# Recurrence chunks: small products over four 64x64 tiles of the array, transposes as 128x128 instructions

## What was changed

Values by token are stacked on the partitions by the parity `p` of their chunk (chunk `e = 2i + p`) instead of by head. The products that go between the two layouts (`ba_of`, `ka_of`, `l_of`, `ry_of`, `gh_of`) read one half of the partitions and write another, in the order `TILES`, so all four 64x64 tiles of the array are used in turn. The turns of a, b, v and k become `pe.transpose` of 128x128 against a 128x128 identity that is loaded with the masks; v moves from `l_and_v` to stand beside k. `w_of`, `d_of`, `mv_of` and `az_of` keep their products and order. The results of `ry_of` and `gh_of` lie by parity in two banks, so their four copies per unit become eight of half the size, in which VectorE and ScalarE take the two banks in opposite order. Other hunks only change index helpers, semaphore counts and the list of carried tensors.

```diff
+        TILES = ((0, 0), (1, 1), (0, 1), (1, 0))
...
+        def at(u, c, p, i, kind):
+            return pp[heads[c], u, 2 + p, (kind * half + i) * RC:(kind * half + i + 1) * RC]
+        def part(u, p, kind):
+            return pp[:, u, 2 + p, kind * half * RC:(kind + 1) * half * RC].rearrange("p (i t) -> p i t", i=half)
...
                 def ba_of(n):
                     s = n % SLOTS
                     pe.wait_ge(loaded[s], 48 * (n // SLOTS + 1))
-                    for c, e in wide:
-                        h = heads[c]
-                        mm = pe.matmul(two(n % 2, 0)[h, e], bk(s)[h, 0, tok[e]], ar(s)[h, :, tok[e]], start=True, stop=True)
+                    for i in range(half):
+                        for c, p in TILES:
+                            h, own = heads[c], tok[2 * i + p]
+                            mm = pe.matmul(two(n % 2, 0)[heads[p], chunk(c, i)], bk(s)[h, 0, own], ar(s)[h, :, own],
+                                           start=True, stop=True)
                     mm.then_inc(ba_done, 1)
...
-                    for c, e, which in split:
-                        h = heads[c]
-                        if which == 0:
-                            mm = pe.matmul(one(u, 2)[h, e], ar(s)[h, 0, tok[e]], bk(s)[h, 0, tok[e]], start=True, stop=True)
-                        else:
-                            mm = pe.matmul(one(u, 3)[h, e], vT(s)[h, tok[e]], eye[h, :], start=True, stop=True)
+                    for i in range(half):
+                        for c, p in TILES:
+                            h, own = heads[c], tok[2 * i + p]
+                            mm = pe.matmul(pp[heads[p], u, 2 + c, i * RC:(i + 1) * RC], ar(s)[h, 0, own], bk(s)[h, 0, own],
+                                           start=True, stop=True)
                     mm.then_inc(lv_done, 1)
+
+                def turn(u, bank, rows):
+                    for i in range(half):
+                        mm = pe.transpose(pp[:, u, bank, i * P:(i + 1) * P], rows[:, i * P:(i + 1) * P], ident[:])
+                    return mm
 
                 def a_and_b(n):
                     u, s = n % 2, n % SLOTS
                     pe.wait_ge(ka_masked, n + 1)
-                    for c, e, which in split:
-                        h = heads[c]
-                        src = (bk(s) if which else ar(s))[h, 0, tok[e]]
-                        mm = pe.matmul(one(u, which)[h, e], src, eye[h, :], start=True, stop=True)
-                    mm.then_inc(ab_done, 1)
-
-                def k_of(n):
-                    pe.wait_ge(v_copied, n + 1)
-                    for c, e in narrow:
-                        h = heads[c]
-                        mm = pe.matmul(one(n % 2, 3)[h, e], bk(n % SLOTS)[h, 1, tok[e]], eye[h, :], start=True, stop=True)
-                    mm.then_inc(k_done, 1)
+                    turn(u, 0, ar(s)[:, 0, :])
+                    turn(u, 1, bk(s)[:, 0, :]).then_inc(ab_done, 1)
+
+                def v_and_k(n):
+                    u, s = n % 2, n % SLOTS
+                    pe.wait_ge(x_steps, n + 1)
+                    turn(u, 2, vT(s))
+                    turn(u, 3, bk(s)[:, 1, :]).then_inc(k_done, 1)
...
                 def ry_of(n):
                     u, s = n % 2, n % SLOTS
                     pe.wait_ge(az_copied, n + 1)
-                    for c, e, which in split:
-                        h = heads[c]
-                        if which == 0:
-                            mm = pe.matmul(one(u, 2)[h, e], az[h, u, e, 0, :], ba[h, s, e, 1, :], start=True, stop=True)
-                        else:
-                            pe.matmul(one(u, 3)[h, e], az[h, u, e, 1, :], ba[h, s, e, 1, :], start=True, stop=False)
-                            mm = pe.matmul(one(u, 3)[h, e], rows[h, u, V_, e, :], ka[h, s, e, 1, :], start=False, stop=True)
+                    for i in range(half):
+                        for p, c in TILES:
+                            h, f = heads[p], chunk(c, i)
+                            pe.matmul(at(u, c, p, i, 0), az[h, u, f, 0, :], ba[h, s, f, 1, :], start=True, stop=True)
+                        for p, c in TILES:
+                            h, f = heads[p], chunk(c, i)
+                            pe.matmul(at(u, c, p, i, 1), az[h, u, f, 1, :], ba[h, s, f, 1, :], start=True, stop=False)
+                        for p, c in TILES:
+                            h, f = heads[p], chunk(c, i)
+                            mm = pe.matmul(at(u, c, p, i, 1), rows[h, u, V_, f, :], ka[h, s, f, 1, :], start=False, stop=True)
                     mm.then_inc(ry_done, 1)
...
                 def add_r(n):
                     u = n % 2
                     dve.wait_ge(ry_done, n + 1)
-                    dve.tensor_tensor(r_all[:, n, :], pp[:, u, 2, :], ar(n % SLOTS)[:, 1, :], ALU.add).then_inc(r_ready, 1)
+                    for p in range(2):
+                        if p:
+                            dve.wait_ge(y_ready, 2 * n + 1)
+                        dve.tensor_tensor(by_parity(r_all[:, n, :], p), part(u, p, 0), by_parity(ar(n % SLOTS)[:, 1, :], p),
+                                          ALU.add).then_inc(r_ready, 1)
...
                 def copy_y(n):
                     u = n % 2
                     act.wait_ge(ry_done, n + 1)
-                    act.activation(y_all[:, n, :], pp[:, u, 3, :], ACT.Copy).then_inc(y_ready, 1)
+                    act.activation(by_parity(y_all[:, n, :], 1), part(u, 1, 1), ACT.Copy).then_inc(y_ready, 1)
+                    act.wait_ge(r_ready, 2 * n + 1)
+                    act.activation(by_parity(y_all[:, n, :], 0), part(u, 0, 1), ACT.Copy).then_inc(y_ready, 1)
...
                 for n in range(0, KD, 2):
-                    copy_v(n)
-                    copy_v(n + 1)
                     copy_ab(n)
                     copy_ab(n + 1)
+                    copy_v(n)
                     copy_k(n)
+                    copy_v(n + 1)
                     copy_k(n + 1)
```

More of the change, by code:

```diff
@@ L2503, in _ @@
                         load(i + 1, u)
-                for to, name in zip(masks, ("mask2", "lmask", "emask", "eye2")):
+                for to, name in zip(masks, ("mask2", "lmask", "emask", "eye2", "ident")):
                     sp.dma_start(to[:], d[name]).then_inc(masks_loaded, 16)
@@ L2697, in rwkv_chunks @@
         sb, ps = tensors(nc, ctx)
-        _, ar01, bk01, vT01, mask2, lmask, emask, eye = carried
+        _, ar01, bk01, vT01, mask2, lmask, emask, eye, ident = carried
         ar23 = sb("rc_ar", [P, 2, 2, T])
@@ L2728, in two, with chunk, by_parity, turned @@
             return pp[:, u, bank:bank + 2, :].rearrange("p b w -> p (b w)").rearrange("p (e s t) -> p e s t", e=NC_, s=2)
+        def chunk(c, i):
+            return c * half + i
+        def at(u, c, p, i, kind):
+            return pp[heads[c], u, 2 + p, (kind * half + i) * RC:(kind * half + i + 1) * RC]
+        def part(u, p, kind):
+            return pp[:, u, 2 + p, kind * half * RC:(kind + 1) * half * RC].rearrange("p (i t) -> p i t", i=half)
+        def by_parity(t, p):
+            return t.rearrange("p (i e t) -> p e i t", e=2, t=RC)[:, p]
+        def turned(u, bank):
+            return pp[:, u, bank, :].rearrange("p (i c t) -> p c i t", i=half, c=2)
+        def by_head(t):
+            return t.rearrange("p (c i) t -> p c i t", c=2)
         def over(t):
@@ L2758, in _ @@
                 for n in range(SLOTS, KD):
-                    sp.wait_ge(r_ready, n - SLOTS + 1)
+                    sp.wait_ge(r_ready, 2 * (n - SLOTS + 1))
                     sp.wait_ge(stored[n % 2], STORED)
@@ L2775, in ka_of, with l_of @@
                     pe.wait_ge(ba_masked, n + 1)
-                    for c, e in wide:
-                        h = heads[c]
-                        mm = pe.matmul(two(n % 2, 0)[h, e], bk(s)[h, 1, tok[e]], ar(s)[h, :, tok[e]], start=True, stop=True)
+                    for i in range(half):
+                        for c, p in TILES:
+                            h, own = heads[c], tok[2 * i + p]
+                            mm = pe.matmul(two(n % 2, 0)[heads[p], chunk(c, i)], bk(s)[h, 1, own], ar(s)[h, :, own],
+                                           start=True, stop=True)
                     mm.then_inc(ka_done, 1)
-                def l_and_v(n):
+                def l_of(n):
                     u, s = n % 2, n % SLOTS
                     if n >= 2:
-                        pe.wait_ge(g_ready, n - 1)
-                        pe.wait_ge(h_ready, n - 1)
-                    for c, e, which in split:
-                        h = heads[c]
-                        if which == 0:
-                            mm = pe.matmul(one(u, 2)[h, e], ar(s)[h, 0, tok[e]], bk(s)[h, 0, tok[e]], start=True, stop=True)
-                        else:
-                            mm = pe.matmul(one(u, 3)[h, e], vT(s)[h, tok[e]], eye[h, :], start=True, stop=True)
+                        pe.wait_ge(g_ready, 2 * (n - 1))
```

(73 more changed lines are left out.)

## What the kernel has to compute

```python
def _wkv7_step(state, inp):
    r_t, w_t, k_t, v_t, a_t, b_t = inp
    sa = jnp.einsum('bhvk,bhk->bhv', state, a_t)
    state = (state * w_t[:, :, None, :] + sa[..., None] * b_t[:, :, None, :]
             + v_t[..., None] * k_t[:, :, None, :])
    y = jnp.einsum('bhvk,bhk->bhv', state, r_t)
    return state, y
...
    state0 = jnp.zeros((B, H, N, N), f32)
    _, y = lax.scan(_wkv7_step, state0, xs)
```

## Where the time went without the edit

| | us |
|---|---|
| time, median of 3 runs | 3858.76 |
| profiled execution's own time | 3858.49 |
| span of the profile | 3856.7 |
| TensorE matmul (PE) busy | 3599.8 |
| TensorE weight load (PEld) busy | 2924.3 |
| VectorE (DVE) busy | 2326.4 |
| ScalarE (ACT) busy | 1483.4 |
| GpSimd (POOL) busy | 1343.7 |

### Its profile

The page is one execution under the profiler, slowest core; times in us unless marked ns, Lnnn a source line. Parts: engine busy times, 40 slices in busy tenths (PEclk is TensorE's granted clock), DMA queues, the critical chain, the costliest instruction groups (busy, mean ns, idle before and its releaser), DMA issues. The chain is left out here.

```text
span 3856.7 us, 60542 instructions
## 1 busy us (share of the span) xinstructions
PE 3599.8 (93%) x23229; PEld 2924.3 (76%) x23229; DVE 2326.4 (60%) x3622; ACT 1483.4 (38%) x2431; POOL 1343.7 (35%) x831
## 2 busy tenths in 40 slices
PE   8999997989989999999998998995999978889998
PEld 4787766879989999788885447993888854678887
DVE  5712176508998886888888564337566225745652
ACT  3212265325538993333332332212255203424540
POOL 3734300526784335532220003214243511423443
PEclk9999998999999999999999999997899988698999
DMA  7624302535679889999995352002333244033331
GB/s 277 217 91 136 140 36 93 171 134 182 208 245 320 320 321 360 370 369 353 357 354 181 111 159 77 32 4 97 103 87 98 109 136 80 1 114 87 95 117 58
DMA packets 372285, 655.40 MB, mean 170 GB/s; under 512 B 24136, under 2 KB 231752, under 8 KB 368884
## 3 DMA queue, kind: packets, MB, share of 16 engines
q1 hardware_dynamic: 324764, 476.97, 38.2%
q0 software_dynamic: 36864, 134.23, 9.3%
q10 hardware_dynamic: 10456, 41.40, 2.8%
HBM read 554.47 MB, written 98.06 MB: 169 GB/s over the span
## 5 line engine op out<-in xcount | busy, mean ns | idle before, releaser
L96 PE MATMUL ex_hb<-wb_x_hi,ex_uh 128*128 128x384 f32 x1024 | 350.2, 342 | 22.2 <-POOL ex_ul L1676 22.2
L2336 POOL TENSOR_TENSOR pf_wl<-pf_raw,pf_wh 128x2048 fp32r<-128x2048 f32 x48 | 222.2, 4631 | 395.3 <-ACT pf_wh L2283 395.3
L97 PE MATMUL ex_hb<-wb_x_lo,ex_uh 128*128 128x384 f32 x1024 | 344.2, 336 | 0.0
L98 PE MATMUL ex_hb<-wb_x_hi,ex_ul 128*128 128x384 f32 x1024 | 344.0, 336 | 0.0
L96 PE MATMUL es_ob<-es_vh,es_ah 128*128 128x512 f32 x768 | 300.1, 391 | 11.9 <-DVE es_al L2045 11.9
L96 PE MATMUL pf_acc<-wb_x_hi,pf_wh 128*128 128x512 f32 (+2 forms) x768 | 302.7, 394 | 4.7 <-DVE wb_x_lo L2378 4.7
L97 PE MATMUL pf_acc<-wb_x_lo,pf_wh 128*128 128x512 f32 (+2 forms) x768 | 302.1, 393 | 0.0
L98 PE MATMUL pf_acc<-wb_x_hi,pf_wl 128*128 128x512 f32 (+2 forms) x768 | 302.1, 393 | 0.0
L97 PE MATMUL es_ob<-es_vl,es_ah 128*128 128x512 f32 x768 | 299.7, 390 | 0.0
L98 PE MATMUL es_ob<-es_vh,es_al 128*128 128x512 f32 x768 | 299.5, 390 | 0.0
L2024 POOL DMA_INDIRECT es_near<-in_peer_v,wb_picked x128 | 165.0, 1289 | 339.1 <-DVE wb_po L2048 333.8
(11 more groups left out here) (520 smaller groups left out, 9219.5 us busy)
## 6 DMA issues: line engine op xcount, KB each, us to landing
ex_u<-in_uT SPq DMA_DIRECT2D x128, 512.0 KB
es_v<-in_peer_v SPq DMA_DIRECT2D x31, 2048.0 KB
pf_raw<-in_w_up SPq DMA_DIRECT2D x88, 512.0 KB, 5.0
ip_raw<-in_w_in SPq DMA_DIRECT2D x112, 256.0 KB, 4.3
scratch_act<-ex_ge SPq DMA_DIRECT2D x128, 192.0 KB
scratch_G<-eg_gates ACTq DMA_DIRECT2D x12, 2048.0 KB
es_ge<-scratch_act SPq DMA_DIRECT2D x31, 768.0 KB
es_g<-scratch_G SPq DMA_DIRECT2D x31, 768.0 KB
```

What stands on the lines that cost most here:

```text
L96: pe.matmul(out, left[0], right[0], start=start, stop=False)
L97: pe.matmul(out, left[0], right[1], start=False, stop=False)
L98: return pe.matmul(out, left[1], right[0], start=False, stop=stop)
L2336: pool.tensor_tensor(wl[:, u], raw[:, u], wh[:, u].bitcast(F32), ALU.subtract).then_inc(w_lo, 1)
```

## Measured

The kernel now needs 1.1% less time.

| | before | after |
|---|---|---|
| time, median | 3859.66 us | 3821.82 us |
| profiled execution's own time | 3858.49 us | 3821.82 us |
| span of its profile | 3856.7 us | 3820.0 us |
| chunk stage, first product to start of the last state map | 261.8 us | 223.3 us |
| TensorE busy in it | 254.4 us | 195.6 us |

The ratio is 0.9891 (95% interval 0.9865 to 0.9917): 1.1% faster. The median after is over five executions, one of which ran wholly at a lowered clock (5111.11 us) and is left out of the ratio; the other four took 3806.24 to 3827.35 us, median 3818.97 us. They lie further apart than those of the kernel before (3856.55 to 3864.51 us). All of the gain is in the chunk stage: it is 38.5 us shorter in the profiles, the whole span 36.7 us.

The account below looks back on a forecast made before the run. TensorE was taken to bound the chunk stage. Transposes (15 us) and halved four-tile products (46 us), less 6 us of waits, gave about 3803 us; the issue limit gave about 3830. Predicted 3824 us, range 3802 to 3850.

Parts of the forecast that it names:

- TensorE bounds the stage: Chunk stage: TensorE busy 237.5 of its 245 us, VectorE only 92, so TensorE's savings shorten the run almost in full.
- The row that the prediction read: Profile row of the chunk stage, giving TensorE busy for 237.5 of 245 us and VectorE for 92.
- Transposes, forecast 15 us: Turns of a, b, v and k: about 4 us a unit become 2.1 us, about 15 us over eight units.
- Four tiles, forecast 46 us by halving: ba, ka, gh, ry and l: 11.5 us a unit halved to 5.8, 46 us over eight units.
- 14 us and a little if no pass can start faster than every 30 ns: Chunk-stage products: only ba and ka gain, 14 us, ry and gh a few more; with transposes about 33 us.
- The open question: Products over four tiles: whether the halving is reached, as no row shows a pass in under about 30 ns.
- 6 us for waits at the seams of a pair: Chunk stage: 6 us taken off the saving for waits at the seams of a pair.
- The masks of VectorE and the handover of the half copies: Chunk stage, counted against the gain: masks of 1.23 us outlast a halved ba of 0.9 us; half copies need engine handovers.
- full halving: Case for the products over four tiles: their time halves in full, kernel about 3803 us.
- the issue limit: Case for the products over four tiles: TensorE can't issue passes faster than about 30 ns, kernel about 3830 us.

## Looking back

### Why the prediction was right, and where it missed

The main cause of the 38 us is that TensorE, which bounds the chunk stage, has 58.8 us less work there (254.4 to 195.6 us busy), of which 20.3 us come back as time in which it waits, most of it for its own instructions. Three parts of the change share the 38.5 us by which the stage is shorter: even work for the two tiles in ry and gh (the products of `ry_of` and `gh_of`) 10.9 us, the new layout with four tiles 11.4 us, the 128x128 transposes 16.2 us. They are read as steps from one measured kernel to the next, so in another order the shares could differ:

| kernel | time | stage | TensorE busy | not busy |
|---|---|---|---|---|
| before | 3859.7 us | 261.8 us | 254.4 us | 7.4 us |
| + ry and gh evened out, still two tiles | 3848.0 us | 250.9 us | 243.2 us | 7.7 us |
| + new layout with four tiles, copies in halves | 3835.1 us | 239.5 us | 202.8 us | 36.7 us |
| + 128x128 transposes (the changed kernel) | 3821.8 us | 223.3 us | 195.6 us | 27.7 us |

The times come from three sets of runs, in which the kernel before took 3859.7, 3860.7 and 3858.7 us.

- **"TensorE bounds the stage, so its savings come off the end almost in full, until the copies out of PSUM become the limit."** Right as to where the gain lies: the stage is 38.5 us shorter, the profiled span 36.7 us. But only two thirds of the 58.8 us of saved work came off, and 18.1 of the 20.3 us that did not are waits for instructions, not for the copies. The row that the prediction read ended at 2585 us, 17 us before the stage did, which changed no term.
- **Transposes, forecast 15 us.** Right in size: with the transposes alone put back as 64x64 products the stage was 16.2 us longer and the kernel 13 us slower. Yet only 7.2 us of that is less work. The transposes cost about what was expected (14.9 us for 128, 0.12 us each against 0.13); it is the 64x64 products that had become cheaper. In the new layout their 1024 passes (two for each product) took 22.7 us; in the kernel before they took about 32 us (an estimate from its busy times: 15.8 us for a and b, 8.3 for k, and half of the 15.7 in which those of v take turns with those of l). The other 9.0 us is less waiting, mostly because 128 transposes replace 1024 passes that TensorE has to be supplied with; 2.4 us of it is one gap that data loads made longer.
- **Four tiles, forecast 46 us by halving, or 14 us and a little if no pass can start faster than every 30 ns.** The open question was answered both ways: passes of 64 columns started every 14.6 ns, so there is no such floor in a burst, and tiles that share rows do stream at once; but over more than 128 passes the supply of instructions allowed only one in 27 to 28 ns, close to that floor. ba and ka, with 128 columns a pass, went from 32.2 to 19.1 us of work, close to the 14 us forecast for them. And the step took one cost for another. ry and gh, at 36 ns a pass, were booked as limited by two tiles; 11 us of their time was uneven work, one tile having two products for each one of the other. The kernel before with only that order evened took 3848.0 us. Evenness (11.2 us) and the new layout with four tiles (40.4 us) together took off 51.6 us of work; some 9 us of that is the turns that became cheaper in the new layout, so about 42 us stand against the 46 of the forecast.
- **"6 us for waits at the seams of a pair."** This is the term that failed: 20.3 us of idle time was added, and not at the seams. The masks of VectorE and the handover of the half copies, which the prediction named, show under 2 us among TensorE's waits. 18.1 us is named issue, waits for no semaphore, and falls mostly inside ry and gh. It is a wait for the instruction stream. Four observations carry that. Making the products of ry twice cost 27 ns of stage for each added pass, though passes between gaps start every 14.6 ns. With the data loads moved out of the way the gaps came every 3.6 to 3.7 us, wherever the program stood. The stage's instruction queue moved 51 packets, 0.84 MB, for 6528 passes of two instructions: 256 instructions a packet, 128 passes, which at 27 to 28 ns are 3.5 to 3.6 us. And each of the 13 waits named issue ended 1.2 to 1.6 us after the end of such a packet. At 30 ns a pass, the kernel before used a packet in 3.8 us and stayed just below that limit.
- **What the loads add.** In the first two pairs the loads of the next units start as ry ends and fill the DMA engines (360 GB/s); the gap there was 3.3 and 3.8 us, and behind each the granted clock was 0.52 for 3.2 us, in which 24 passes took 0.64 us instead of 0.35. Loads started after gh instead shortened the stage by 5.0 us and the longest gap to 1.8 us. The loads held up the instructions' own packets: ahead of the two long gaps the packet started 3.8 and 4.5 us after TensorE had last gone on, with the loads moved 1.1 and 1.2 us after, and the gaps shrank by 2.5 and 3.3 us, within 0.2 us of what the packets gained. Where the packet waited meanwhile, in its queue or ahead of it, is not shown.
- **The sum.** 3824 us was forecast and 3821.82 us measured. The forecast lay between its two cases, full halving (3803 us) and the issue limit (3830 us), and the truth did too, for a reason of its own: bursts at full halving, with waits for instructions between them. That it came within 3 us is in part luck: 3824 us stands for some 41 us of saved work less 6 us of waits, and the trace shows 58.8 us less 20.3 us.

What stays open: the order of the tiles. With all products of two tiles put before those of the other two, the kernel took 3824.29 us, as much as the changed one. That does not show four tiles to be worth nothing: the trace shows tiles running ahead into the next step, so it was not a strict two-tile run; and most of what its passes lost (18.4 us of work) it regained in waits (12.3 us less for issue). It does fit the limit by instruction supply: where that allows a pass in 27 to 28 ns, four tiles have little to give ry and gh over two at 29 ns, and the gain of ba and ka alone (13.1 us of work) is as large as the 11.4 us of that step. That is a reading; a strict two-tile run in the new layout was not tried.

Two statements of the Trainium skill bear on this. Its page "Advanced Engine Details and Errata", section "ISA Cache", says that a line of the instruction cache holds 16 KB, 256 instructions. The packets of this trace agree (0.84 MB in 51). By the Trainium skill's page "TensorEngine Tiling (Array Packing)", section "Key Properties", tiles operate independently and can load weights and multiply in parallel. The 14.6 ns a pass over four tiles, against 29 ns over two, agree.

### What to carry to other kernels

Before more tiles are used for small products, count the work that each tile gets at a time: here a fifth of the cost of ry and gh was one tile waiting for the other, and reordering loops took it away with nothing else changed. When passes get short, compare their rate with that of the instruction stream: 128 passes in about 3.6 us, 27 to 28 ns each, was the sustained limit here, so an instruction that does more (a transpose of 128x128 in place of eight passes) is worth more than its busy time, and bulk loads are best kept away from such a burst.

### What was not expected of the hardware

- TensorE's sustained rate was limited by the arrival of its own instructions: 27 ns a pass of two instructions, while bursts ran at 14.6 ns. Each wait ended 1.2 to 1.6 us after a 16 KB packet of its instruction queue.
- Behind an idle gap of 3.3 us the granted clock was 0.52 over the next 3.2 us; around gaps of 0.8 and 1.3 us in the third pair it was 1.00 (2508 to 2515 us). With the loads moved it fell once more all the same, in the second pair (0.91 from 2444 to 2460 us), where no gap was over 1.6 us.
- Products of different tiles started out of program order: with the products of two tiles put before those of the other two, ry's first at 2451.83 us, passes of the ba ahead of it until 2452.14 us.
